# Value products of gated prompt attention from split weights and split values, with the turn two blocks behind the logits

### What does this kernel compute?

```python
def fox_prompt(q, k, v, lf):
    ...
    f_cum = jnp.cumsum(lf, axis=1)
    f_keys = f_cum.transpose(0, 2, 1)
    def block(args):
        qb, fb, start = args
        logits = jnp.einsum('bthd,bshd->bhts', qb, k).astype(jnp.float32) * F_SCALE
        logits = logits + fb.transpose(0, 2, 1)[..., None] - f_keys[:, :, None, :]
        qpos = start + jnp.arange(Q_BLOCK)
        logits = jnp.where(kpos[None, :] <= qpos[:, None], logits, -jnp.inf)
        p = jax.nn.softmax(logits, axis=-1)
        return jnp.einsum('bhts,bshd->bthd', p.astype(v.dtype), v)
```

### What was edited?

Weights and values are split into a high and a low F32R part. The value tile holds the high part in columns 0 to 63 and the low part in 64 to 127, so one product with the high weights and one with the low weights replaces a float32 product; out3 adds the two halves. The sum of the weights now comes from the exponential (accum_out), VectorE inverts it, and ScalarE scales the block before its turn. The turn comes two blocks behind the logits, with three logits buffers; ScalarE writes the high part out of PSUM, VectorE the low part. The values are double-buffered, split one head ahead, and the order of fills and page loads changes.

```diff
-        lg = take("lg", [P, 2, SEQ])
-        pt = take("pt", [P, 20 * 256])
-        vf = take("vf", [P, NCH, P])
+        lg = take("lg", [P, 3, SEQ])
+        pth = take("pth", [P, 14 * 256], F32R)
+        ptl = take("ptl", [P, 14 * 256], F32R)
+        vf = take("vf", [P, 2, NCH, P], F32R)
...
-        FILL = [[8, 2, 0, 0, 2, 0, 2, 0]] + [[2, 2, 2, 1, 1, 2, 2, 2]] * (HF - 1)
+        FILL = [[6, 1, 1, 1, 1, 1, 2, 1]] + [[1, 2, 1, 2, 2, 2, 2, 2]] * (HF - 1)
...
             def load_v(g):
                 if g:
-                    sp.wait_ge(v_in3, g)
+                    sp.wait_ge(v_lo3, g)
...
                             sp.wait_ge(pt_in, 16)
-                            load_pages(0, 0, 6)
+                            load_pages(0, 0, 2)
...
-            load_pages(0, 6, 14)
+            load_pages(0, 2, 10)
             sp.wait_ge(tp_mm, NCH * HF)
-            load_pages(0, 14, 16)
+            load_pages(0, 10, 13)
+            sp.wait_ge(pv_mm, 4 * HF)
+            load_pages(0, 13, 16)
...
+            def low_v(g):
+
+                pool.wait_ge(v_in3, g + 1)
+                nc.gpsimd.tensor_tensor(vf[:, g % 2, :, DH:], v3[:], vf[:, g % 2, :, 0:DH].bitcast(F32), ALU.subtract).then_inc(v_lo3, 1)
...
+            def exp3(s):
+                i = s % NCH
+                act.wait_ge(nb_done, s + 1)
+                l = lg[:, s % 3, 0:(i + 1) * P]
+                nc.scalar.activation(l, l, ACT.Exp, bias=nb[:, i:i + 1], accum_out=rsum[:, i:i + 1]).then_inc(e3_done, 1)
+
+            def scale3(s):
+                i = s % NCH
+                act.wait_ge(rs_done, s + 1)
+                l = lg[:, s % 3, 0:(i + 1) * P]
+                nc.scalar.activation(l, l, ACT.Identity, scale=rinv[:, i:i + 1]).then_inc(p_done, 1)
+
+            def high_p3(s):
+                g, i = s // NCH, s % NCH
+                act.wait_ge(tp_mm, s + 1)
+                if 4 * g + i // 2 > 1:
+                    act.wait_ge(pv_mm, 4 * g + i // 2 - 1)
+                nc.scalar.copy(pt_view(pth, i), tp_bank(i)).then_inc(pt_hi, 1)
...
             for g in range(HF):
                 for i in range(NCH):
...
+                    s = NCH * g + i
+                    if s:
+                        scale3(s - 1)
+                    exp3(s)
+                    if s >= 2:
+                        high_p3(s - 2)
                     done = quarters_before(g, i)
                     for f in range(done // 4, (done + FILL[g][i]) // 4):
                         gate_out3(f)
-                    if i in (4, 6) and g + 1 < HF:
-                        high_qk(g + 1, i // 6)
+                    if i == 3 and g + 1 < HF:
+                        high_v(g + 1)
+                    if i in (4, 5) and g + 1 < HF:
+                        high_qk(g + 1, i - 4)
...
+            def invert3(s):
+                i = s % NCH
+                dve.wait_ge(e3_done, s + 1)
+                nc.vector.reciprocal(rinv[:, i:i + 1], rsum[:, i:i + 1]).then_inc(rs_done, 1)
+
+            def low_p3(s):
+                i = s % NCH
+                dve.wait_ge(pt_hi, s + 1)
+                nc.vector.tensor_tensor(pt_view(ptl, i), tp_bank(i), pt_view(pth, i).bitcast(F32), ALU.subtract).then_inc(pt_out, 1)
+
+            def out3(g, b):
+
                 dve.wait_ge(pv_mm, 4 * g + 2 * b + 2)
-                if m == 0 and g:
+                if b == 0 and g:
                     dve.wait_ge(y_st, 16 * g)
...
+                y, cols = yb[:, b * 512:(b + 1) * 512], slice(b * 512, (b + 1) * 512)
+                own.step(nc.vector.tensor_copy(y, pC[DH:, cols]))
+                nc.vector.tensor_tensor(y, pC[0:DH, cols], y, ALU.add).then_inc(y_done, 1)
...
+                    s = NCH * g + i
+                    if s:
+                        invert3(s - 1)
                     bias3(g, i)
-                    if g and i in (2, 4):
-                        out3(g - 1, 1 + i // 2)
-                    if i in (5, 6):
-                        out3(g, i - 5)
+                    if s >= 2:
+                        low_p3(s - 2)
+                    if g and i == 3:
+                        out3(g - 1, 1)
+                    if i == 7:
+                        out3(g, 0)
...
                 for j in range(2 * m + 2):
                     skip = P if j == 2 * m + 1 else 0
-                    ins = nc.tensor.matmul(pC[:, m * 256 + skip:(m + 1) * 256], vf[:, j, :],
-                                           pt[:, base + j * 256 + skip:base + (j + 1) * 256], start=j == 0, stop=j == 2 * m + 1)
+                    for x in (pth, ptl):
+                        ins = nc.tensor.matmul(pC[:, m * 256 + skip:(m + 1) * 256], vf[:, g % 2, j, :],
+                                               x[:, base + j * 256 + skip:base + (j + 1) * 256],
+                                               start=j == 0 and x is pth, stop=j == 2 * m + 1 and x is ptl)
...
                     logits3(g, i)
-                    if i == 0 and g:
-                        turn_p3(g - 1, 7)
-                    if i == 1 and g:
+                    if s >= 2:
+                        turn_p3(s - 2)
+                    if i in (4, 6):
+                        values3(g, i // 2 - 2)
+                    if g and i in (0, 2):
+                        values3(g - 1, 2 + i // 2)
+                    if i:
                         fill(quarters_before(g, i), FILL[g][i])
```

More of the change, by code:

```diff
@@ L190, in program @@
         top[0] = attn3_base
-        top[0] += 6 * D * 4
+        top[0] += 2 * D * 4
         nF = take("nF", [P, 2, SEQ])
@@ L205, in program @@
         nb = take("nb", [P, NCH])
+        rsum = take("rsum", [P, NCH])
+        rinv = take("rinv", [P, NCH])
         top[0] = max(top[0], attn2_end)
@@ L355, in tp_bank, with pt_base @@
             return pB[:, at:at + (i + 1) * P].rearrange("p (j t) -> p j t", t=P)
+        def pt_base(m):
+            return 0 if m % 2 else 2048
         def pt_view(x, i):
             m = i // 2
-            base = m * (m + 1) * 256
+            base = pt_base(m)
             return x[:, base:base + (2 * m + 2) * 256].rearrange("p (j t) -> p j t", t=256)[:, 0:i + 1, i % 2 * P:(i % 2 + 1) * P]
@@ L483, in program @@
         pt_out = sem("pt_out")
+        pt_hi = sem("pt_hi")
+        e3_done = sem("e3_done")
+        rs_done = sem("rs_done")
+        v_lo3 = sem("v_lo3")
         pv_mm = sem("pv_mm")
@@ L1193, in _ @@
             begin_phase(pool, 3)
-            nc.gpsimd.memset(vf[:, :, DH:], 1.0).then_inc(consts, 1)
             def low_q(g, own, value):
@@ L1215, in load_forget @@
                                    a["cache_lfT"][bass.ds(page, 1)].rearrange("a h s -> (a h) s")).then_inc(lfp_in, 16)
-            low_q(0, consts, 4)
+            low_q(0, consts, 3)
             low_k(0)
+            low_v(0)
             pool.wait_ge(pt_in, 16)
@@ L1225, in _ @@
                         ended = n + 3
+                    if i == 3 and g + 1 < HF:
+                        low_v(g + 1)
                     if i == 4 and g + 1 < HF:
+                        pool.wait_ge(v_lo3, g + 2)
                         low_q(g + 1, f_lo, ended)
-                    if i == 6 and g + 1 < HF:
+                    if i == 5 and g + 1 < HF:
                         low_k(g + 1)
@@ L1567, in high_v @@
                 act.wait_ge(v3_in, 16 * g + 16)
-                if g:
-                    act.wait_ge(pv_mm, 4 * g)
-                nc.scalar.copy(vf[:, :, 0:DH], v3[:]).then_inc(v_in3, 1)
+                if g > 1:
+                    act.wait_ge(pv_mm, 4 * g - 4)
+                nc.scalar.copy(vf[:, g % 2, :, 0:DH], v3[:]).then_inc(v_in3, 1)
             def gate_out3(f):
@@ L1587, in _ @@
             high_qk(0, 1)
+            high_v(0)
             for g in range(HF):
                 for i in range(NCH):
-                    if i == 0 and g:
[L1591 to L1596, removed]
+                    s = NCH * g + i
[4 more added lines that the diff above has]
+                        high_p3(s - 2)
                     done = quarters_before(g, i)
@@ L1599, in _ @@
                         gate_out3(f)
-                    if i in (4, 6) and g + 1 < HF:
-                        high_qk(g + 1, i // 6)
+                    if i == 3 and g + 1 < HF:
+                        high_v(g + 1)
+                    if i in (4, 5) and g + 1 < HF:
+                        high_qk(g + 1, i - 4)
+            scale3(NCH * HF - 1)
+            high_p3(NCH * HF - 2)
             done = quarters_before(HF - 1, NCH)
@@ L1604, in _ @@
                 gate_out3(f)
-            out_p3(HF - 1, 7)
+            high_p3(NCH * HF - 1)
             for f in range((done + TAIL[0]) // 4, IN3 // 4):
@@ L2024, in bias3 @@
                 dve.wait_ge(lg_mm, 8 * g + i + 1)
-                if g or i >= 2:
-                    dve.wait_ge(tp_mm, 8 * g + i - 1)
+                if g or i >= 3:
+                    dve.wait_ge(tp_mm, 8 * g + i - 2)
                 if i == 0:
@@ L2029, in bias3 @@
```

(53 more changed lines are left out.)

### What does the profiler show before the change?

How to read it: one execution, slowest core, us unless ns; L and a number is a source line. 1 busy time by engine, 2 the same in 40 slices (tenths; PEclk the granted TensorE clock), 3 DMA queues, 4 the chain that set the end, 5 groups by cost and what they waited for, 6 DMA issues and landing times.

```text
span 1868.5 us, 29895 instructions
## 1 busy us (share of the span) xinstructions
PE 1816.3 (97%) x11901; PEld 1721.2 (92%) x11901; DVE 926.1 (50%) x1349; ACT 701.6 (38%) x1132; POOL 793.8 (42%) x521
## 2 busy tenths in 40 slices
PE   6999999999899999999999989999999999999999
PEld 5777999998889899878999989999999999999998
DVE  5460054644465664036731754444444455864864
ACT  6321134443454543136321633333333334533442
POOL 0221112220332232133464097766766658871840
PEclk9999999999999999999999999999999999999999
DMA  6212524551434346855441332322332277653522
GB/s 201 81 40 80 177 69 152 174 166 58 136 103 126 92 148 198 270 198 200 125 158 63 123 91 72 101 69 69 88 85 69 68 270 245 208 190 109 196 66 89
DMA packets 217638, 243.96 MB, mean 131 GB/s; under 512 B 25802, under 2 KB 179214, under 8 KB 217506
## 3 DMA queue, kind: packets, MB, share of 16 engines
q1 hardware_dynamic: 206674, 224.50, 38.9%
q10 hardware_dynamic: 9808, 17.50, 2.5%
q0 software_dynamic: 1024, 0.13, 0.1%
HBM read 186.68 MB, written 55.42 MB: 130 GB/s over the span
## 4 chain that ended last, share of the span: by engine, by line
PE 83%; DVE 5%; issue 4%; DMA 3%; ACT 2%; POOL 2%; DVEq 0%; ACTq 0%; SPq 0%; POOLq 0%
PE bank L2452 17%; PE pair L2795 17%; PE pair L2840 9%; PE bank L2692 7%; PE bank L2795 6%; PE pair L2692 5%; PE bank L2407 4%; PE bank L2840 3%; PE pair L2577 2%; PE pair L2407 2%; PE bank L2390 2%; DVE yb L2046 2%; DMA scratch_yT<-yb 1%; PE pair L2562 1%; PE pair L2464 1%
## 5 line engine op out<-in xcount | busy, mean ns | idle before, releaser
L2452 PE MATMUL bank<-acth,fwh 128*128 128x352 f32 x768 | 261.2, 340 | 2.9 <-DVE nrow L2016 1.8
L2795 PE MATMUL pair<-xfh,wfh 128*128 128x264 f32 x880 | 250.3, 284 | 0.0
L2795 PE MATMUL pair<-xfh,wfl 128*128 128x264 f32 x880 | 250.0, 284 | 0.0
L1141 POOL TENSOR_TENSOR fwl<-fraw,fwh 128x1024 fp32r<-128x1024 f32 x32 | 76.5, 2389 | 407.1 <-ACT fwh L1410 407.1
L2795 PE MATMUL pair<-xfl,wfh 128*128 128x264 f32 x880 | 249.2, 283 | 0.0
L2452 PE MATMUL bank<-acth,fwl 128*128 128x352 f32 x768 | 249.0, 324 | 0.0
L2452 PE MATMUL bank<-actl,fwh 128*128 128x352 f32 x768 | 248.7, 324 | 0.0
L1339 POOL TENSOR_TENSOR wdl<-wdr,wdh 128x1024 fp32r<-128x1024 f32 x66 | 163.8, 2484 | 101.8 <-ACT wdh L1769 101.2
L1304 POOL TENSOR_TENSOR wfl<-rawA,wfh 128x512 fp32r<-128x512 f32 x105 | 139.0, 1326 | 149.9 <-ACT wfh L1689 149.9
L2255 DVE TENSOR_TENSOR hbl<-hbr,hbh 128x352 fp32r<-128x352 f32 x66 | 144.0, 2181 | 75.0 <-ACT hbh L1771 75.0
L2795 PEld LDWEIGHTS pair<-xfl,wfh 128*128 128x128 f32 x880 | 165.5, 188 | 0.0
(11 more groups left out here) (461 smaller groups left out, 4636.4 us busy)
## 6 DMA issues: line engine op xcount, KB each, us to landing
wdr<-in_w_down SPq DMA_DIRECT2D x66, 512.0 KB, 3.8
rawA<-in_w_gu SPq DMA_DIRECT2D x43, 512.0 KB, 5.4
fraw<-in_w_in SPq DMA_DIRECT2D x32, 512.0 KB, 4.9
scratch_zT<-fout ACTq DMA_DIRECT2D x24, 528.0 KB, 3.6
hbr<-scratch_hf SPq DMA_DIRECT2D x66, 176.0 KB, 3.9
scratch_hf<-hst SPq DMA_DIRECT2D x42, 264.0 KB, 3.2
gs<-scratch_zT SPq DMA_DIRECT2D x16, 528.0 KB, 3.7
kvg<-in_cache_kv SPq DMA_DIRECT2D x16, 512.0 KB, 5.9
```

What stands on the lines that cost most here:

```text
L1141: nc.gpsimd.tensor_tensor(fwl[j][:], fraw[j][:], fwh[j][:].bitcast(F32), ALU.subtract).then_inc(f_lo, 1)
L2452: ins = nc.tensor.matmul(BANK[u % 2][:, 0:TW], w[j][:, k, :], x[:, k, cut(t)], start=m == 0, stop=m == 3 * KC - 1)
L2795: ins = nc.tensor.matmul(out, w[i][:, f, k * P:(k + 1) * P], x[j][f][:, k, sub(s)], start=k == 0 and (i, j) == (0, 0), stop=k == 3 and (i, ...
```

### How fast was the old version?

| | |
|---|---|
| time, median of 3 runs (lowest to highest) | 1870.17 us (1869.37 to 1872.02) |
| profiled execution's own time, its span | 1870.13 us, 1868.5 us |
| busy in the span: PE, DVE, ACT, POOL | 97%, 50%, 38%, 42% |
| busy from 599 to 632 us: PE, DVE, ACT, POOL | 32.41, 19.68, 16.49, 9.16 us |
| float32 value products, first and last start | 484.1 us, 731.1 us |
| exp3, 64 of them, mean | 777 ns |
| copy out of PSUM (out_p3), 64, mean | 639 ns |
| bias and maximum (L2030), 64, mean | 750 ns |
| reciprocal of 64x256 (L2046), 32, mean | 1759 ns |
| copy of the values (L1570), 8, mean | 621 ns |

### Faster or slower?

The kernel now needs 3.8% more time.

The kernel with the change took 1940.86 us (median of 4 runs, 1935.62 to 1941.80) against 1869.77 us before: a ratio of 1.0377, interval 1.0364 to 1.0389. It is 71 us slower. The forecast named the right side, but 1910 us and a range that ended at 1936 us.

A forecast was written before the change was run, and what follows sets the result against it. The hand-over loop of VectorE and ScalarE, not TensorE, was to set each head: about 26 us for the loop plus 24 us for the values' load, less 10 us for overlap, giving 1910 us, range 1878 to 1936.

The forecast's parts named there:

- The step that VectorE and ScalarE take turns in a strict loop: Prompt attention: VectorE and ScalarE alternate in strict order, 3.87 us a step, so this loop and not TensorE sets the head.
- The size of the loop: Prompt attention: eight steps 31 us, with output sums and hand-overs some 34 us; +3.3 us per head, about 26 us in all.
- the forecast's 40 us: Whole kernel: 50 us from the loop and the values' load, less 10 us for overlap that the sum doesn't see.
- The wait for the load of the values: ScalarE in block 3: the load follows the previous head's store; about 4 us not covered, in six heads, 24 us.
- The products at half the price: TensorE's value products: 40 records per head at about 0.115 us, not 0.2; 3.4 us per head, 27 us on the path.

### Why was the prediction right in kind and too small?

**The main cause.** The change lost its time to the order in which ScalarE works off its new instructions, at two places, and not to the value products. With both places put right (the values split in block 6 in place of block 3, the high copy of the weights ahead of the next exponential) the kernel took 1867.8 us, as the kernel before (1868.4 us, ratio 1.0001, interval 0.9988 to 1.0013), where the change as it was made took 1940.9 us. The first edit alone gave back 24.3 us (1916.5 us), the second alone 47.7 us (1893.1 us).

**The step that VectorE and ScalarE take turns in a strict loop: right.** The program orders of the two engines leave one chain: maximum and bias, exponential, high copy, low part, inversion, next maximum. The trace after has it link by link, and VectorE waits for the high copy in all 64 blocks, 130.2 us. The swap of two statements, which lets the high copy run beside VectorE's bias, nearly halved that wait (72.5 us).

**The size of the loop: the step that failed.** The forecast gave the loop 34 us per head against 30.9 before, 26 us in all, and then took 10 us off its whole sum for overlap that it hadn't seen. Measured, with the wait for the load moved out of the way, the loop alone costs 48 us (1916.5 against 1868.4 us), 37.4 us per head. The prices of its links were right but for the bias (0.63 us in that run, 0.52 forecast): low part 0.758 us (0.75 forecast), inversion 0.153 (0.16), reading the sum 0.186 (0.19), the two output steps 1.38 us per half (1.35). VectorE's wait for the high copy, 104.7 us in that run or 13.1 us per head, is what exponential, read, copy and hand-over come to (0.77 + 0.19 + 0.62 + some 0.05 = 1.63 us, eight times 13.0). What the sum lacked was TensorE as a link. It was counted as always ahead, once it had less to do; but VectorE stood for 22.6 us ahead of its maxima in that run, nearly 3 of the 3.4 us per head by which the forecast fell short, and each of these 19 stops ends 0.04 to 0.05 us after the last matmul of that block's logits. Of the 22.6 us, 7.6 lie ahead of block 2. There it is mostly TensorE's lower clock: it stands 2.5 us before the turn of the last block, its next 12 matmuls run at 1.2 GHz, and the logits of block 2 come up to 1.5 us late. With 14 useless matmuls in that gap the stops ahead of block 2 fell to 2.0 us in all, and the kernel became 5.5 us faster, 1911.0 us, with more work. Another 8.7 us lie ahead of block 3 (1.4 us in most heads), where the granted clock was 0.96 to 1.00 in the 4 us before: that is TensorE's own work between two short blocks. The last 6.3 us lie ahead of block 7, and their cause stays open. The loop's 48 us and the load's 24 us add up to about the 71 us measured, so the overlap that was taken off didn't exist: the forecast's 40 us lacked 22 us in the loop and these 10. Idle time of TensorE was not free.

**The wait for the load of the values: right, and its size too, in part by luck.** The forecast said that the copy moved to block 3, behind a store that is ready only at the end of that block, leaves about 4 us open in six heads, 24 us. The trace has six waits of 34.5 us in all, 5.75 us each in the mean: in one of them ScalarE comes to the load at 642.35 us, 1.9 us before the store ahead of that load is issued (644.28 us). Moving the copy gave back 24.3 us; ScalarE's wait for gate products grew by 13.6 us meanwhile, so that the close agreement is partly luck.

**The products at half the price: right per record, too large in sum.** A record of 256 columns was put at 0.115 us in place of 0.2; 16 of them went from 3.25 to 1.85 us, 0.116 us each. But 27 us of saving on the path was too much: with nothing changed but these products the kernel before became 17.2 us faster (1851.3 us, ratio 0.9906, interval 0.9889 to 0.9922). In that run TensorE's matmuls still wait up to 1.6 us for the bias on VectorE in nine blocks (6.1 us) and twice for a low part of the keys from GpSimd (3.4 us). So the cheaper products are worth 17 us by themselves. The change as it was made takes 90 us more than that kernel: 73 us came back with the two orders, and 16.5 us are left.

**What stays open.** With both orders right the kernel is 16.5 us above the one with the cheaper products alone. VectorE still waits 40.8 us for high copies and TensorE's turns 16.0 us for low parts there; whether these make up all of it wasn't tried. In the two profiled executions, which are 11.7 us apart (1862.6 and 1850.9 us), TensorE's own waits in the attention come to 23.2 us with both orders right and to 12.6 us with the cheaper products alone, so that most of that difference is TensorE standing. Nor was the cost of the lower clock in the change as it was made measured by itself: its mean granted clock from 470 to 800 us was 0.89, but part of the slow matmuls lies in time that TensorE had to spare.

### What carries over to other kernels?

When work moves from the full engine to two half-empty ones, write down the order of both programs and walk the chain across them once: here the busy shares of VectorE and ScalarE were about half, and yet their turns set the pace, by one statement in the wrong place. An instruction that waits for a load belongs behind the point where the load can have landed, counted from what must be done before it is issued, since everything behind it on that engine waits too. And when TensorE, which was full before, begins to wait, reckon with the lower clock for its next matmuls.

### What did the runs show of the hardware?

TensorE's stops mostly cost twice. After 3.44 us and after 2.5 us without work its matmuls of 352 columns came 0.29 us apart in place of 0.16, at a granted clock of 0.50 (1.2 GHz). In the kernel after, 14 of the 16 longest stops between 470 and 800 us (2.3 to 4.7 us) had a granted clock of 0.50 at their end or within 1.3 us of it; after one of 3.22 us, which ended at 732.41 us, it stayed at 1.00 for all the gate matmuls behind it. Useless matmuls in the gap of 2.5 us kept the 2.4 GHz there, and the mean granted clock from 470 to 800 us rose from 0.92 to 0.95. The Trainium skill ("TensorE: Matmul & The Clock Gate", section "What's actually happening") says that the lower clock is the default and that activity releases it; by that rule, filling the gap keeps the clock, and the trace agrees.

A VectorE instruction of one element per partition, the bias, took between 0.22 and 2.24 us. Of the 64 in the kernel after, the 16 that took over 0.3 us end within 0.02 us of the end of a GpSimd subtraction (of 2.3 to 2.4 us, once of 1.3 us), and none of the other 48 lies inside one: one that began at 658.18 us ended at 659.83, GpSimd's at 659.82. The Trainium skill ("SBUF — State Buffer", section "Who interferes with whom") has it that a VectorE instruction with two inputs in SBUF contends with a GpSimd instruction that reads SBUF. By that rule the bias, with the maximum and the gate's column as inputs, must wait, and the trace agrees. The mean of this instruction was 0.52 us before the change and 0.61 us after; in a loop that passes through it 64 times, that is 5.6 us more. Against 0.22 us each, all 64 took some 25 us more (an estimate, 38.9 us less 64 x 0.22); no run took these waits out.
